# GpSimd's gathers paced, decay rows fetched by DMA, and logits over 128 rows in a decoder block with expert retrieval

## What was changed

In stage V, GpSimd issues a row only when the third row before it has landed, waits for each batch of eight coefficient columns to land before it begins the next, and has six row buffers instead of ten. VectorE deals out its additions one row at a time instead of two. In the attention, the summed log gates are written to memory once, and the row of each head is read back by DMA, broadcast to 128 partitions, into a ring of four buffers; the selection matrix, the two matmuls and ScalarE's copy go. Each head has its own query tile of 128 rows, in which the 64 rows of the other head of the pair are zeros (set by GpSimd), so that the logits are products over 128 rows; VectorE writes the normalized queries in two halves.

```diff
-ROWS = 10
+ROWS = 6
+IN_FLIGHT = 3
+DECAY_RING = 4
...
+    decay_dram = nc.dram_tensor("decay_rows", (HEADS, T), F32).ap()
...
-        qn = at("qn", 32, [P, CT, T], F32)
+        q_of = [at(f"q_of{h}", (32, 34, 36, 38, 81.25, 101.25, 103.25, 105.25)[h], [P, T], F32) for h in range(HEADS)]
-        decay = at("decay", 71, [P, 2, T], F32)
+        decay = at("decay", 71, [P, DECAY_RING, T], F32)
...
@@ SyncE @@
+            def decay_load(h):
+                d = h % DECAY_RING
+                if h >= DECAY_RING:
+                    sp.wait_ge(logits_taken, 4 * (h - DECAY_RING + 1))
+                sp.dma_start(decay[:, d, :], decay_dram[h:h + 1, :].to_broadcast([P, T])).then_inc(decay_in[d], 16)
             for c in range(RING, C_CONV + before + RING):
                 load_front(c)
+                if c == C_Q + RING + 4:
+                    sp.wait_ge(neg_f_ready, 1)
+                    sp.dma_start(decay_dram, neg_f[:, :]).then_inc(decay_stored, 16)
+            sp.wait_ge(decay_stored, 16)
+            for h in range(DECAY_RING):
+                decay_load(h)
...
@@ GpSimd @@
-            with pool.Fori(1, C_E // RING) as i:
+            for c in range(RING, 2 * RING):
+                lo_part(c, c % RING)
+            pool.wait_ge(ada1_done, 2)
+            pool.wait_ge(ahi_ready, DK // 2)
+            pool.wait_ge(lo_ready, 2 * RING)
+            for h in range(HEADS):
+                other = slice((1 - h % 2) * HD, (2 - h % 2) * HD)
+                if h >= 1:
+                    pool.wait_ge(zeros_ready, h)
+                g.memset(q_of[h][other, :], 0.0).then_inc(zeros_ready, 1)
+            pool.wait_ge(zeros_ready, HEADS)
+            with pool.Fori(2, C_E // RING) as i:
...
             def fetch_row(m):
...
                     pool.wait_ge(row_added, m - ROWS + 1)
+                if m >= IN_FLIGHT:
+                    landed = m - IN_FLIGHT
+                    pool.wait_ge(row_in[landed % ROWS], 16 * (landed // ROWS + 1))
...
             def fetch_coef(m):
                 n, t = m // PAIR, m % PAIR
+                b = n // COEFS - 1
+                if m % (PAIR * COEFS) == 0 and b >= 0:
+                    pool.wait_ge(coef_in[b % COEF_RING], 16 * PAIR * COEFS * (b // COEF_RING + 1))
...
-            ahead = 4 * COEFS
+            ahead = 2 * PAIR * COEFS
...
@@ ScalarE: neg_hi and decay_take(h) removed @@
...
@@ VectorE @@
-                dst, g1 = (qn, gqs[:, :]) if i < CT else (kn, sm[:, SM_GK:SM_GK + 1])
-                v.scalar_tensor_tensor(dst[:, i % CT, :], ps[:, QK_BANKS[i % 4], :], g1, rstd[:, :],
-                                       ALU.mult, ALU.mult).then_inc(qk_ready, 1)
+                if i >= CT:
+                    v.scalar_tensor_tensor(kn[:, i % CT, :], ps[:, QK_BANKS[i % 4], :], sm[:, SM_GK:SM_GK + 1], rstd[:, :],
+                                           ALU.mult, ALU.mult).then_inc(qk_ready, 1)
+                    return
+                for b in range(2):
+                    own = slice(b * HD, (b + 1) * HD)
+                    last = v.scalar_tensor_tensor(q_of[2 * i + b][own, :], ps[own, QK_BANKS[i % 4], :], gqs[own, :],
+                                                  rstd[own, :], ALU.mult, ALU.mult)
+                last.then_inc(qk_ready, 1)
...
-                for n in range(rows_done(e), rows_done(e + 1)):
+                for m in range(rows_done(e), rows_done(e + 1)):
                     dve.drain()
-                    add_rows(n)
+                    add_row(m)
...
-                return max(0, e - BEHIND) * NK // (NK - BEHIND)
+                return max(0, e - BEHIND) * PAIR * NK // (NK - BEHIND)
...
@@ TensorE @@
-            def decay_row(h):
-
-                if h >= 1:
-                    pe.wait_ge(logits_taken, 4 * h)
-                mm(ps[:, 3, :], pick_r[:, column(h)], neg_hi[:, :], start=True, stop=False)
-                mm(ps[:, 3, :], pick_r[:, column(h)], neg_lo[:, :], start=False, stop=True).then_inc(decay_done, 1)
...
-                mm(ps[:, 2 + q % 2, 0:n], qn[half, h // 2, column(q)], kn[half, h // 2, 0:n], start=True, stop=False)
+                mm(ps[:, 2 + q % 2, 0:n], q_of[h][:, column(q)], kn[:, h // 2, 0:n], start=True, stop=False)
```

More of the change, by code:

```diff
@@ L157, in build @@
         probs_t = [at(f"probs_t{k}", 66 + (0, 2, 3.5, 4.5)[k], [P, T - k * P], F32) for k in range(TT)]
-        decay = at("decay", 71, [P, 2, T], F32)
-        pick = at("pick", 75, [HEADS, HEADS * P], F32)
+        decay = at("decay", 71, [P, DECAY_RING, T], F32)
         zbuf = at("zbuf", 79, [P, T + 2], F32)
         neg_f = at("neg_f", 68, [HEADS, T], F32)
-        neg_hi = at("neg_hi", 81.25, [HEADS, T], F32R)
-        neg_lo = at("neg_lo", 101.25, [HEADS, T], F32R)
-        pick_r = at("pick_r", 103.25, [HEADS, HEADS * P], F32R)
         sq = at("sq", 85.25, [P, 2, T], F32)
@@ L214, in build @@
         value = at("value", 22, [P, PAIRED, D], F32)
-        rows = [at(f"rows{m}", (14, 18, 30, 34, 38, 42, 46, 50, 54, 58)[m], [P, D], F32) for m in range(ROWS)]
+        rows = [at(f"rows{m}", 38 + 4 * m, [P, D], F32) for m in range(ROWS)]
         acc = at("acc", 86, [P, PAIR, D], F32)
@@ L269, in build @@
         neg_f_ready = sem("neg_f_ready")
-        neg_hi_ready = sem("neg_hi_ready")
-        neg_lo_ready = sem("neg_lo_ready")
+        zeros_ready = sem("zeros_ready")
         qsq_ready = sem("qsq_ready")
@@ L278, in build @@
         qk_ready = sem("qk_ready")
-        decay_done = sem("decay_done")
-        decay_ready = sem("decay_ready")
+        decay_stored = sem("decay_stored")
+        decay_in = [sem(f"decay_in{d}") for d in range(DECAY_RING)]
         logits_done = sem("logits_done")
@@ L440, in _ @@
                 tiles = head_tiles(h)
+                if 1 <= h <= HEADS - DECAY_RING:
+                    decay_load(h + DECAY_RING - 1)
                 for a in tiles[:ADA_RING]:
@@ L549, in lo_part @@
                  .then_inc(lo_ready, 1)
[L551 to L557, removed]
+            pool.wait_ge(consts, 13)
             g.iota(token[:, :], [[P, PAIR]], base=0, channel_multiplier=1,
@@ L703, in _ @@
                     head_root(i - 1)
[L704 to L710, removed]
             def conv_part(n):
@@ L727, in _ @@
             split_front(C_CONV + 4)
-            decay_take(0)
             for h in range(HEADS + 1):
@@ L731, in _ @@
                     split_front(C_CONV + step_chunks(h)[0] + 3)
+                if h == 1:
+                    act.wait_ge(decay_stored, 16)
                 if h >= 1:
@@ L745, in _ @@
                     conv_part(n)
-                if h + 1 < HEADS:
-                    decay_take(h + 1)
                 if h < HEADS:
@@ L1010, in _ @@
                     head_normed(i - 1)
[L1011 to L1016, removed]
             head_normed(2 * CT - 1)
@@ L1061, in _ @@
                 if h < HEADS:
-                    dve.wait_ge(decay_ready, h + 1)
+                    dve.wait_ge(decay_in[h % DECAY_RING], 16 * (h // DECAY_RING + 1))
                     if h >= 2:
@@ L1067, in _ @@
                         dve.wait_ge(logits_done, 4 * h + q + 1)
-                        v.tensor_tensor_reduce(out=probs[b][q][:, :], in0=ps[:, 2 + q % 2, 0:n], in1=decay[:, b, 0:n],
+                        v.tensor_tensor_reduce(out=probs[b][q][:, :], in0=ps[:, 2 + q % 2, 0:n], in1=decay[:, h % DECAY_RING, 0:n],
                                                scale=1.0, scalar=LOWEST, op0=ALU.add, op1=ALU.max,
@@ L1296, in scale_coefs, with add_row @@
                 dve.drain()
-            def add_rows(n):
-                if n % COEFS == 0:
+            def add_row(m):
+                n, t = m // PAIR, m % PAIR
+                if m % (PAIR * COEFS) == 0:
                     scale_coefs(n // COEFS)
[L1302 to L1310, removed]
+                dve.wait_ge(row_in[m % ROWS], 16 * (m // ROWS + 1))
+                row, factor = rows[m % ROWS][:, :], coef[:, t, n:n + 1]
+                if n == 0:
+                    v.tensor_scalar(acc[:, t, :], row, factor, None, ALU.mult).then_inc(row_added, 1)
+                else:
+                    v.scalar_tensor_tensor(acc[:, t, :], row, factor, acc[:, t, :], ALU.mult, ALU.add)\
+                     .then_inc(row_added, 1)
             def rows_done(e):
-                return max(0, e - BEHIND) * NK // (NK - BEHIND)
+                return max(0, e - BEHIND) * PAIR * NK // (NK - BEHIND)
             for e in range(NK):
@@ L1463, in _ @@
                     head_squares(i - 1)
-            def decay_row(h):
-                if h >= 1:
-                    pe.wait_ge(logits_taken, 4 * h)
-                mm(ps[:, 3, :], pick_r[:, column(h)], neg_hi[:, :], start=True, stop=False)
-                mm(ps[:, 3, :], pick_r[:, column(h)], neg_lo[:, :], start=False, stop=True).then_inc(decay_done, 1)
             def logits(h, q):
-                n, half = (q + 1) * P, slice(h % 2 * HD, (h % 2 + 1) * HD)
+                n = (q + 1) * P
```

(9 more changed lines are left out.)

## The program it belongs to

```python
# x (512, 1024); h = modulated rms_norm(x); p = h @ w_in
cb, cc, ch, q, k, v, fg = split(p)                 # 512 columns each, fg: 8
y_conv = cb * causal_conv3(cc * ch)
q, k = rms_norm per head (8 heads of 64)
F = cumsum(log_sigmoid(fg + b_fgate))              # (512, 8)
for each block i of 128 queries:                   # forgetting attention
    logits = q_i @ k[:en].T * 64**-0.5 + F[q] - F[k], causal mask
    y_att_i = softmax(logits) @ v[:en]
x = x + g1 * (concat(y_conv, y_att) @ w_out)
h2 = modulated rms_norm(x)
s1, s2 = h2 @ w_q against two sets of 128 sub keys # 8 heads
eidx, g = top 16 of the 16 x 16 sums of the two top 16; softmax
a = gelu(h2 . expert_u[eidx]) * g                  # 128 of 16384 experts per token
x = x + g2 * (a @ expert_v[eidx])
```

## Where the time went without the edit

| what | before |
|---|---|
| time, median of 3 runs | 1641.07 us (1639.6 to 1641.33) |
| profiled execution | 1640.34 us, span 1638.5 us |
| TensorE matmuls busy | 1600.7 us (98%) |
| VectorE, ScalarE, GpSimd busy | 1180.1, 698.2, 1029.1 us |
| DMA traffic | 441.92 MB, mean 270 GB/s |
| indirect fetches of rows (L578) | 256, median 6.7 us from issue to landing |
| indirect fetches of coefficients (L584) | 256, median 5.7 us to landing |
| addition of one row on VectorE (L1309) | 254, mean 1281 ns |
| GpSimd idle before L578 | 131.6 us, of it 71.7 for L1309 |

### Its profile

One profiled execution on the slowest core, in us unless ns is written; L12 is line 12 of the kernel. 1 busy time (PEld: TensorE's weight loads), 2 busy tenths in 40 slices (PEclk: granted clock), 3 DMA queues, 4 the chain that ended last, 5 costly groups with the idle time before them and its releaser, 6 DMA issues.

```text
span 1638.5 us, 29269 instructions
## 1 busy us (share of the span) xinstructions
PE 1600.7 (98%) x10186; PEld 1453.4 (89%) x10186; DVE 1180.1 (72%) x1885; ACT 698.2 (43%) x1001; POOL 1029.1 (63%) x714
## 2 busy tenths in 40 slices
PE   6899999799999999999999999999999999999998
PEld 4786667688999999999999999999999999999997
DVE  7586456778996998879946666666666676667666
ACT  4444332333665555554443333333333333333332
POOL 5342213243788777778867777777777777777760
PEclk9899999899999999999999999999999999999999
DMA  7323435332587798888889999999999999999993
GB/s 309 119 77 130 140 117 185 112 103 81 171 230 229 248 283 257 290 257 289 275 329 347 342 361 347 381 358 347 361 372 352 352 363 370 346 354 367 363 361 113
DMA packets 173941, 441.92 MB, mean 270 GB/s; under 512 B 22976, under 2 KB 72256, under 8 KB 173760
## 3 DMA queue, kind: packets, MB, share of 16 engines
q1 hardware_dynamic: 128832, 306.93, 54.1%
q0 software_dynamic: 45056, 134.38, 22.6%
HBM read 405.58 MB, written 35.65 MB: 269 GB/s over the span
## 4 chain that ended last, share of the span: by engine, by line
PE 51%; issue 28%; POOL 18%; DMA 1%; DVE 1%; SPq 0%; POOLq 0%; ACT 0%; DVEq 0%; ACTq 0%
PE ps L1626 27%; POOL wlo L548 17%; PE ps L1349 8%; PE ps L1350 8%; PE ps L1351 8%; DMA gelu_spill<-gout 1%; DMA ada<-w_ada 1%; DVE adasum L930 0%; POOL alo L567 0%; DVE xt L1334 0%; DVE acc L1309 0%; SPq L403 0%; POOLq L547 0%; POOLq L569 0%; PE ps L1410 0%
## 5 line engine op out<-in xcount | busy, mean ns | idle before, releaser
L1349 PE MATMUL ps<-ahi,whi 128*128 128x256 f32 (+1 forms) x2320 | 712.8, 307 | 1.5 <-ACT gout L788 1.2
L1351 PE MATMUL ps<-ahi,wlo 128*128 128x256 f32 (+1 forms) x2320 | 686.3, 296 | 0.0
L1350 PE MATMUL ps<-alo,whi 128*128 128x256 f32 (+1 forms) x2320 | 686.0, 296 | 0.0
L548 POOL TENSOR_TENSOR wlo<-raw,whi 128x1024 fp32r<-128x1024 f32 x178 | 439.7, 2479 | 362.7 <-ACT whi L615 362.5
L1626 PE MATMUL ps<-prod,value 128*128 128x256 f32 x2048 | 463.5, 379 | 0.0
L1349 PEld LDWEIGHTS ps<-ahi,whi 128*128 128x128 f32 x2320 | 444.0, 191 | 15.7 <-issue 2.1
L1350 PEld LDWEIGHTS ps<-alo,whi 128*128 128x128 f32 x2320 | 444.4, 192 | 13.4
L1351 PEld LDWEIGHTS ps<-ahi,wlo 128*128 128x128 f32 x2320 | 443.8, 191 | 11.2
L1626 PEld LDWEIGHTS ps<-prod,value 128*128 128x128 f32 x2048 | 379.6, 190 | 46.8
L578 POOL DMA_INDIRECT rows<-w_stream,row_at x256 | 323.8, 1265 | 131.6 <-DVE acc L1309 71.7
L1309 DVE SCALAR_TENSOR_TENSOR acc<-rows,coef,acc 128x1024 f32<-128x1024 f32 x254 | 315.0, 1281 | 12.6 <-issue 1.7
(11 more groups left out here) (218 smaller groups left out, 1238.7 us busy)
## 6 DMA issues: line engine op xcount, KB each, us to landing
raw<-w_stream SPq DMA_DIRECT2D x304, 512.0 KB, 4.9
values_in<-w_stream SPq DMA_DIRECT2D x128, 512.0 KB, 6.6
ada<-w_ada SPq DMA_DIRECT2D x48, 512.0 KB, 5.5
gelu_spill<-gout SPq DMA_DIRECT2D x128, 128.0 KB, 3.9
gate_spill<-gblock SPq DMA_DIRECT2D x8, 2048.0 KB, 8.9
gates<-gate_spill SPq DMA_DIRECT2D x32, 512.0 KB, 7.9
rows<-w_stream,row_at POOLq DMA_INDIRECT x256, 6.7
coef<-gelu_spill,coef_at POOLq DMA_INDIRECT x256, 5.7
```

Source lines behind the costliest of these rows:

```text
L548: g.tensor_tensor(wlo[:, s, :], raw[:, s, :], whi[:, s, :].bitcast(F32), ALU.subtract)\
L1349: mm(out, shi, mhi, start=n == 0, stop=False)
L1350: mm(out, shi, mlo, start=False, stop=False)
L1351: last = mm(out, slo, mhi, start=False, stop=n == len(pairs) - 1)
```

## A guess before measuring

TensorE was taken to bound the kernel nearly everywhere the change acts. Gains of 5.2 + 0.3 + 1.3 = 6.8 us, plus 0.9 for the clock, took 1641.1 down by 7.7 to 1633.4 us, range 1629.5 to 1638.5.

## On the chip

Slower: a run takes 4.2% more time than it did.

The changed kernel took 1710.62 us, median of 10 runs (1698.85 to 1716.14), against 1639.43 us for the kernel before beside it. The ratio is 1.0424, 95% interval 1.0399 to 1.0448: 71 us slower, where 7.7 us faster had been forecast. Of all runs of this document one, of 1707.42 us, was slow beside the others of its kernel (the last of the experiments) and enters no median.

What follows compares the result with a forecast made beforehand.

Steps and rivals of the forecast that it cites:

- the term for stage V: Expert stage: three rows in flight and a ring of six thin out DMA traffic nothing on TensorE awaits; zero.
- a row asked for six additions, 19 us, ahead: Expert stage: a ring of six still has a row asked for about 19 us before it is needed.
- a gain of 1.3 us at the end: Kernel end: three additions instead of four follow the last product, each 1.28 us; 1.3 us goes.
- the 0.5 forecast: Kernel end: TensorE's last wait of 1.8 us shrinks to about 0.5 us.
- 5.2, 0.3 and 0.9: Attention: 5.2 us for decay matmuls, 0.3 for the wait for the copied decay row, 0.9 for the clock.
- The decay matmuls: Attention: two matmuls per head leave, 0.65 us eight times, 5.2 us.
- 128 rows in place of 64: Attention: logits stream the same columns through 128 rows instead of 64, at no change of time.
- One dip out of two: Attention: of two 8 us stretches at clock 0.79, one may recover; 1.7 us at even chance, 0.9 on average.

Runs made afterwards that it cites:

- the last of the experiments: The changed kernel with ten row buffers instead of six and without the limit of three rows in flight, batch wait and single additions kept: 1687.5 us, ratio 1.0293.

## Looking back

### Why the prediction was wrong

**The main cause.** The kernel became 4.2% slower because GpSimd now waits, before each of 31 batches of coefficient fetches, for the batch whose last fetch it issued one row earlier. Each wait takes about 4.0 us, 125.2 us in all. With this wait alone taken out of the changed kernel it took 1630.8 us in place of 1710.6, with everything else of the change kept. With this wait alone put into the kernel before, that took 1668.3 us in place of 1638.7.

**The step that failed** was the term for stage V: since no wait of TensorE leads back to a gather, except one of 1.8 us at the very end, holding GpSimd back was put at zero. The premise is true of the kernel before and says nothing of how much holding back it bears. The wait between batches has no term of its own in the prediction. GpSimd read as busy for 63% of the span, but in stage V a row and a coefficient took it 2.8 us on average (1.27 and 0.99 us for the two instructions, 0.5 between them), and TensorE took 3.16 us for the tile's share of one row (6.33 us a tile, two rows). The figure to use was its slack: the 71.7 us in which it waited for a free row buffer, and a lead: stage V (807.1 us) was 20 us longer than all that GpSimd did and waited in it (787.1 us), where 3 to 8 us are left in the kernels in which GpSimd sets the stage. The change spends 125.2 us for batches and 34.2 for rows in flight. Since 159.4 is far over both together, the stage became GpSimd's: it took 883.6 us in place of 807.1. The prediction had both sides at hand: 31 waits of most of the coefficients' 5.7 us landing, less the 1.5 us that one row's issue covers, are 130 us, an estimate from the profile of before.

**The waits travel.** The prediction reckoned that a row asked for six additions, 19 us, ahead would hide any pause. A lead hides a pause as long as there is time to win it back, not a lack of rate. GpSimd fell behind until it no longer waited for buffers (7.0 us in all), and from then on each pause reached VectorE, which waited 296.4 us for rows. VectorE's additions stand in one queue with the products for TensorE, which waited 56.2 us for them. The rest of what TensorE lost in stage V is clock, as said below. With ten buffers in place of six the changed kernel took 1719.6 us, so the ring was no cause.

**What adds to it.** The limit of three rows in flight costs about 13 us more (1698.5 us without it), and about 30 us where there are ten buffers (1719.6 with it, 1687.5 without). The additions dealt out one row at a time, which the prediction counted as a gain of 1.3 us at the end, cost some 25 to 33 us more while GpSimd is short: batch wait and single additions, with ten buffers and no limit, took 1687.5 us, batch wait and paired additions 1668.3 us with the slower attention. The indirect instructions took 588 us in the one and 557 in the other. In the traces an indirect instruction with no VectorE instruction beside it always took 0.94 to 0.95 us (92 of them, between 900 and 1600 us of the changed kernel), and beside an addition alone 1.13 us on average and up to 2.00 (132 of them). The Trainium skill, page SBUF — State Buffer, section "SBUF: two separate sides", says that VectorE and GpSimd share a pair of ports, and that of a VectorE instruction with two inputs in SBUF and a GpSimd instruction that reads SBUF the one that starts first blocks the other. The additions have two such inputs, and the trace agrees in direction for them. It doesn't for the products that VectorE makes for TensorE, which have two as well: beside one of them alone 99 indirect instructions of the kernel before took 0.94 to 0.95 us, no longer than with nothing beside them. Why single additions overlap worse than paired ones was not isolated. With the batch wait alone 50 to 65 us had been expected and 29.7 measured. That forecast took GpSimd's instruction time as fixed, where it fell by 20.8 us, and left out the lead of some 17 us; why the instructions became shorter than in the kernel before is open.

**The end of the kernel.** The last wait shrank from 1.8 to 0.7 us, near the 0.5 forecast. It doesn't show in the times: the kernel with single additions and no batch wait (1630.8 us) and the one with paired additions (1630.0) can't be told apart.

**The attention, right in direction and too small.** Alone, that part took 1630.0 us against 1638.7: 8.7 us gained, where 5.2, 0.3 and 0.9 had been summed to 6.4. The decay matmuls were sized rightly, 0.65 us a head. That 128 rows in place of 64 would leave the time as it was proved wrong: logits and transposes of a head went from 4.26 to 3.37 us. Six of the eight heads gained 0.75 to 1.00 us here and a seventh 0.3, together 5.6 us. Against that stand waits the prediction lacked. In the second head TensorE now comes too early: it waits 1.0 us for VectorE before the transposes, and then the logits wait 3.3 us for VectorE, which is busy with modulation terms, as its timeline shows:

```profile
137.66 2.66 DVE L943 TENSOR_SCALAR adasum<-ada,silu 128x1024 f32<-128x1024 f32 x1
140.41 1.28 DVE L945 SCALAR_TENSOR_TENSOR adasum<-ada,silu,adasum 128x1024 f32<-128x1024 f32 x1
141.62 0.28 DVE L1083 CUSTOM_DVE_ANT_0 probs<-ps,decay 128x128 f32<-128x128 f32 x1
```

**The clock.** One dip out of two going was forecast at even chance. Stretches of TensorE in the changed kernel (busy us, matmuls, granted clock, DMA share, GB/s):

```profile
136.00:144.00 8.00, 3.70 (x16) 0.74 0.28 85
144.00:152.00 8.00, 8.00 (x31) 0.83 0.41 144
176.00:184.00 8.00, 7.77 (x31) 0.79 0.21 52
224.00:232.00 8.00, 8.00 (x39) 1.00 0.55 182
```

The dip at 224 us is gone, the one at 176 stays, and the new wait of 3.3 us brings another around 140, so the clock gave nothing back in sum.

The prediction had no clock term for stage V, where the granted clock was 1.00 throughout in the kernel before. In the changed kernel it fell in or right after eight of the 26 waits for products. Here TensorE waited 3.6 us, until 1080.21 (the same columns):

```profile
1075.00:1080.00 5.00, 1.60 (x14) 0.85 0.92 324
1080.00:1085.00 5.00, 4.79 (x11) 0.50 0.80 220
```

Of the 2048 matmuls of stage V's product 93 took over 450 ns, the longest 797, where each took 377 to 382 in the kernel before. From its first to its last product, stage V held 805.3 us of busy TensorE before and 826.7 after: of its 76.5 us more, some 21 are the same matmuls taking longer and the rest are waits. No run shows how long the stage would be at full clock; in its length GpSimd's time, 879.8 us with all waits, leaves 3.8 us.

### What to carry to other kernels

Before an engine is held back, add up what it will wait and set that against its slack in the stage, which is the time it spends waiting for its consumer to free buffers, and the lead with which it finishes; neither the busy share of the span nor the absence of waits on the critical engine is that number. A wait for the most recent transfer costs most of a landing each time (4.0 of 5.4 us here), and no ring behind it restores a rate. No run shows a gain from this one: the changed kernel took 1630.8 us without it and 1710.6 with it. Where the critical engine is made to wait, count its clock too: 3.6 us of waiting were followed by 5 us at half the clock. Work that shares a queue with the producer of the critical engine (here additions and products on VectorE) passes every delay on.

### What the runs showed of the hardware

- An indirect DMA of 128 rows cost GpSimd 0.94 us and 0.30 us to the next, whether it fetched 4 KB or 4 bytes per row; 512 of them at that pace are 635 us, an estimate from these two figures. Beside VectorE's additions one took up to 2.00 us; beside a product of 128x256 alone 0.94 to 0.95 us. Waiting for the one issued a row earlier took 4.0 us each time (31 times, 125.2 us).
- Float32 logits over 64 rows, with their mask matmuls and the head's transposes, took 4.26 us a head, over 128 rows with half of them zero 3.37 us, with the same columns. Going from 128 rows to 64, and from 64 to 128, cost about 0.10 us each time: from mask to logits 0.16 us in place of 0.06, from the first logits to the mask 0.42 in place of 0.32. The weight loads themselves were not shorter, 184 ns over 64 rows and 198 over 128. The Trainium skill, page TensorE: Matmul & The Clock Gate, section "LDWEIGHTS (loading the stationary operand)", says that the time of a weight load goes by its columns and not its rows; the trace agrees about the load, and shows that the spacing of the matmuls still differs.
- TensorE's granted clock fell from 1.00 to 0.50 after a wait of 3.6 us in the changed kernel's stage V, and single matmuls of the product took up to 797 ns in place of 379. Not every wait had that: eight of 26 did.
